# Attention weights scaled by their inverse sums on ScalarE instead of VectorE, in a two-block transformer kernel

### What does this kernel compute?

```python
# block 1: o_a = moba_attention(partial_rope(q_a), partial_rope(k_a), v_a)
s_own = jnp.einsum('hqd,hld->hql', q_c, k_own).astype(jnp.float32) * scale
s_own = jnp.where(k_pos[None, None, :] <= q_pos[:, None], s_own, NEG)
p = jax.nn.softmax(scores, axis=-1)
o = jnp.einsum('hql,hld->hqd', p_own, v_own)
# block 2: the MLA heads, beside 8 stick-breaking heads
s = (q_nope . k_nope + q_rope . k_rope) * mla_scale
w = jax.nn.softmax(jnp.where(causal, s, -jnp.inf), axis=-1)
o_m = jnp.einsum('bhqk,bhkd->bhqd', w, v_mla)
```

### Which lines change?

ScalarE gets the two scalings of head i-1, behind the exponentials of head i; VectorE keeps the inversion of the sums and signals it.

```diff
@@ attention_act
                     last.then_inc(S["exps"], 1)
                 if i >= 1:
                     h = i - 1
+                    b = sc_buf[h % 2]
+                    act.wait_ge(S["sums_inverted"], h0 + h + 1)
+                    nc.scalar.activation(b[:, 0:P], b[:, 0:P], ACT.Copy, scale=rsum[:, h, 0:1])
+                    nc.scalar.activation(b[:, P:3 * P], b[:, P:3 * P], ACT.Copy, scale=rsum[:, h, 1:2]).then_inc(S["weights"], 1)
                     act.wait_ge(S["weights_turned"], h0 + h + 1)
@@ attention_dve
                     dve.wait_ge(S["exps"], h0 + h + 1)
-                    dve_step(nc.vector.reciprocal(rsum[:, h, :], sums[:, h, :]))
-                    b = sc_buf[h % 2]
-                    nc.vector.tensor_scalar(b[:, 0:P], b[:, 0:P], rsum[:, h, 0:1], None, ALU.mult)
-                    nc.vector.tensor_scalar(b[:, P:3 * P], b[:, P:3 * P], rsum[:, h, 1:2], None, ALU.mult).then_inc(S["weights"], 1)
+                    nc.vector.reciprocal(rsum[:, h, :], sums[:, h, :]).then_inc(S["sums_inverted"], 1)
```

### Where does the old version spend its time?

The page is one execution under the profiler, slowest core; times in us unless marked ns, Lnnn a source line. Parts: engine busy times, 40 slices in busy tenths (PEclk is TensorE's granted clock), DMA queues, the critical chain, the costliest instruction groups (busy, mean ns, idle before and its releaser), DMA issues.

```text
span 1760.8 us, 24449 instructions
## 1 busy us (share of the span) xinstructions
PE 1551.6 (88%) x10051; PEld 911.4 (52%) x10051; DVE 571.4 (32%) x947; ACT 423.6 (24%) x634; POOL 90.7 (5%) x75
## 2 busy tenths in 40 slices
PE   3996897889769686899999999999999999999996
PEld 3975896868559465444343434343434343434345
DVE  4347477544542366521110101010101010101015
ACT  4233355444332234111111101011111111111115
POOL 2013102500000003100000000000000000000000
PEclk8997899989879858889999999999999999999998
DMA  6550351035424204649999999999999999999990
GB/s 210 191 192 1 107 182 49 3 97 191 143 75 147 76 20 171 249 187 428 429 429 428 429 428 429 428 428 428 429 428 428 429 429 427 428 429 429 429 418 37
DMA packets 67684, 497.97 MB, mean 283 GB/s; under 512 B 4496, under 2 KB 6560, under 8 KB 41424
## 3 DMA queue, kind: packets, MB, share of 16 engines
q1 hardware_dynamic: 66336, 494.14, 68.8%
q0 software_dynamic: 1296, 3.08, 0.6%
HBM read 496.15 MB, written 1.05 MB: 282 GB/s over the span
## 4 chain that ended last, share of the span: by engine, by line
DMA 39%; PE 19%; DVE 1%; issue 0%; ACT 0%; SPq 0%; DVEq 0%
DMA ring<-in_w_gu_dram 39%; PE ps L1350 10%; PE ps L1370 2%; PE ps L281 2%; PE ps L1608 1%; PE ps L1337 1%; PE ps L1378 1%; PE ps L1323 0%; PE ps L1364 0%; DVE ring_r L356 0%; PE ps L1420 0%; DVE ht L444 0%; DVE fm_r L468 0%; PE ps L1343 0%; DVE xs L1632 0%
## 5 line engine op out<-in xcount | busy, mean ns | idle before, releaser
L1350 PE MATMUL ps<-ring,zb 128*64 128x512 f32 x2080 | 463.7, 595 | 43.2 <-DMA ring<-in_w_gu_dram 43.2
L1350 PEld LDWEIGHTS ps<-ring,zb 128*64 128x64 f32 x2080 | 145.0, 137 | 342.9 <-issue 247.4
L1370 PE MATMUL ps<-ring,extra 128*64 128x512 f32 x1056 | 235.6, 599 | 0.0
L1583 DVE TENSOR_SCALAR extra<-ps 128x512 f32<-128x512 f32 x33 | 22.8, 691 | 587.3 <-PE ps L1350 587.3
L281 PE MATMUL ps<-ht_r,ring_r 128*128 128x256 f32 (+1 forms) x912 | 166.9, 285 | 8.9 <-POOLq L111 8.5
L356 DVE TENSOR_TENSOR ring_r<-ring,ring_r 128x4096 fp32r<-128x4096 f32 (+2 forms) x29 | 125.3, 4323 | 137.4 <-ACT ring_r L352 137.2
L281 PEld LDWEIGHTS ps<-ht_r,ring_r 128*128 128x128 f32 (+1 forms) x912 | 144.1, 194 | 9.3 <-DVEq L111 9.3
L352 ACT ACTIVATE ring_r<-ring 128x4096 fp32r<-128x4096 f32 (+2 forms) x33 | 117.2, 3553 | 129.2 <-DMA ring<-in_w_in_dram 84.1
L1370 PEld LDWEIGHTS ps<-ring,extra 128*64 128x64 f32 x1056 | 73.4, 137 | 138.6 <-issue 138.6
L1478 ACT ACTIVATE extra<-extra 128x512 f32<-128x512 f32 x33 | 20.8, 631 | 476.0 <-DVE extra L1583 476.0
L1337 PEld LDWEIGHTS ps<-pick_s,fm 128*128 128x128 bf16 x1632 | 101.2, 168 | 27.5 <-issue 27.5
(11 more groups left out here) (427 smaller groups left out, 1712.1 us busy)
## 6 DMA issues: line engine op xcount, KB each, us to landing
ring<-in_w_gu_dram SPq DMA_DIRECT2D x130, 2048.0 KB, 24.7
ring<-in_w_dn_dram SPq DMA_DIRECT2D x66, 2048.0 KB, 20.7
ring<-in_w_in_dram SPq DMA_DIRECT2D x23, 2048.0 KB, 9.6
ring<-in_w_branch_a_dram SPq DMA_DIRECT2D x2, 2048.0 KB, 8.4
ring<-in_w_branch_b_dram SPq DMA_DIRECT2D x2, 2048.0 KB, 7.9
ring<-in_w_out_dram SPq DMA_DIRECT2D x2, 2048.0 KB, 9.7
ring<-in_w_o_dram SPq DMA_DIRECT2D x2, 2048.0 KB, 8.9
ring<-in_w_ple_gate_dram SPq DMA_DIRECT2D x2, 2048.0 KB, 24.8
```

What stands on the lines that cost most here:

```text
L1350: last = pe.matmul(ps[64 * (n % 2):64 * (n % 2) + CAP, 4 + n // 2, :], xst[:, k, :], rows[k % 2][:, BANK * n:BANK * n + BANK], start=False ...
L1370: last = pe.matmul(ps[64 * n:64 * n + CAP, 6, :], act_t[:, j, 64 * c:64 * c + CAP], ring[:, 4 + c, D * j + BANK * n:D * j + BANK * n + BAN ...
L1583: nc.vector.tensor_scalar(glu, ps[:, 4, :], 7.0, None, ALU.min).then_inc(S["glu"], 1)
```

### How fast was the old version?

| what | value |
| --- | --- |
| time of the profiled execution / its span | 1762.66 us / 1760.8 us |
| first attention, from the first scores to the last head's output | about 142 to 190.5 us |
| second attention | about 624 to 664 us |
| exponentials of one head on ScalarE, first start to last read of the sum | 144.33 to 145.32 us (activations of 0.40 and 0.49 us, each with a 0.19 us read of the sum) |
| scaling of one head on VectorE | 0.29 and 0.35 us |
| granted TensorE clock 148 to 154, 161 to 166, 166 to 173, 180 to 190 us | 1.00, 0.56, 1.00, 0.70 |
| granted TensorE clock 188 to 240, 625 to 665 us | 1.00, 0.50 |
| wait of L1924 on TensorE between the end of one head's scaling and the next take, first attention | 1.30 us undisturbed, 2.28 us after each long scaling |
| share of the chain that ended last on the DMA of the expert weights | 39% |

### What was expected?

The first attention was taken as bound by a loop through all engines, the second by TensorE at half clock. 4.5 us gained less 2 us lost left 2.5 us, giving 1762.5 us, range 1755 to 1770.

### Faster or slower?

The kernel needs nearly the same time, 0.21% more.

The changed kernel takes 1768.80 us (median of 20 runs, 1765.08 to 1774.19), the kernel before 1765.57 us (20 runs, 1761.46 to 1769.90): ratio 1.0021, 95% interval 1.0012 to 1.0030, so 3.7 us slower. The forecast was 1762.5 us, faster.

What follows compares the result with a forecast made beforehand.

Steps and rivals of the forecast that it cites:

- First attention, forecast 4.5 us gained: First attention: 16 us of stalls and slow TensorE go, 11.5 us are added, so it ends 4.5 us earlier.
- The two long scalings that waited out GpSimd: First attention: VectorE scalings of 7.82 and 6.98 us instead of 0.29 should not stall on ScalarE; 14.2 us go.
- the head's loop: First attention: next head's exponentials and two ScalarE scalings join the loop; some 1.2 us more a head, 6 heads, 7 us.
- ScalarE's two weight splits: First attention: splits of 3.62 us now stand ahead of the scaling; about 2.3 us more each, 4.5 us.
- Second attention, forecast 2 us lost: Second attention: scaling 1.2 to 1.6 us later fits middle heads' slack, costs about 2 us at first and last heads.
- What remains ... passes through to the end: Stages behind the attentions: the remaining 4.5 - 2 = 2.5 us gain reaches the kernel's end.
- The strongest way to slower: First attention: TensorE stays at 1.2 GHz, wait 2.28 us a head, not 1.30; 7 us over 7 heads, kernel 1769.5 us.
- the largest chance: Whole kernel: a time within 0.5% of the kernel before, chance 0.70.

### Why was the prediction wrong?

**The main cause of the measured outcome.** In the second attention ScalarE's scaling makes TensorE wait at four heads, 2.7 us; and this lengthening brings a fall of TensorE's clock from 1.00 to 0.50 in the output products of the next stage, which then take 10.0 us instead of 5.3, and some 2 us more are lost behind them. With the change in the second attention alone the kernel took 0.38% (6.7 us) more than before; with it in the first attention alone, 0.17% (3.0 us) less; the sum is the 3.7 us measured, each part being known to some 2.5 us. That the clock is what costs is shown by the changed kernel with useless products in TensorE's waits of that stage: the clock stayed at 1.00 and the ratio to the kernel before went from 1.0021 to 0.9981.

**First attention, forecast 4.5 us gained: right.** The two long scalings that waited out GpSimd (7.82 and 6.98 us) went. Against that the head's loop grew from 3.62 to 4.67 us (forecast about 4.8), as it now runs through the next head's exponentials on ScalarE, and the second of ScalarE's two weight splits, which now stand ahead of a scaling, cost another 2.0 us (forecast 2.3). The two traces give 4.3 us. Of three other kernels with ScalarE scaling there one gave 4.3 us too and two 3.5 and 3.4 us, with a granted clock of 0.75 and 0.74 from 166 to 173 us.

**Second attention, forecast 2 us lost, at the first and last heads alone: right in mechanism, a little small.** TensorE waited 1.04, 0.35, 0.61 and 0.50 us at heads 0, 1, 6 and 7, 2.7 us in all with what hangs on them. With VectorE scaling at just these four heads the stage took what it did before, and the kernel's ratio was 0.9988 (0.9975 to 1.0002).

**"What remains ... passes through to the end": this step failed.** It took the stages behind the attentions for stiff, so that 2.5 us won would be 2.5 us at the end. The stages kept their order and their waits, but not their clock. The stretch ahead of the output products stood at 1.00 in both kernels with TensorE busy for 6.1 of 9 us, and whether it stayed there behind it hung on 2.7 us of lengthening in the second attention. Extra products put ahead of the second attention of the kernel before, which lengthened that stretch by 2.6 us with the scaling left on VectorE, brought the same fall: 9.9 us for the output products, and 8.3 us on the whole kernel.

**The strongest way to slower named the clock in the wrong place.** It was to stay at half through the first attention and cost 7 us there. It didn't: in the changed kernel the granted clock was 1.00 in the windows from 161 to 180 us, and VectorE's take of a head's output came 1.30 us after the end of ScalarE's scaling (158.57 + 0.49 = 159.06 us, take at 160.36), the same as undisturbed before. The size, 1769.5 us, came near the measured 1768.8 for another reason, so by luck.

The measured time lies in the forecast range and within 0.5% of the time before, to which the largest chance had been given; the direction was wrong.

The Trainium skill, page "TensorE: Matmul & The Clock Gate", section "What's actually happening", says that a gate passes the array's clock fully or at half, by how busy the engine has been of late. The traces agree: the 4 us windows over the products show 1.00 or 0.50, and with the extra products, which change nothing but TensorE's work in its waits, the fall went away.

**What stays open.** By what rule 2.7 us matter isn't settled here. Each kernel has one trace, though the medians of 12 to 20 runs go the way that the traces do. The kernel before was busy for the same 6.1 of 9 us and didn't fall. What sets the traces apart is where the work stood when the clock rose ahead of this stage: 9.7 us behind the copy-out of the second attention in the four kernels without the lengthening, none of which fell in the products, and 10.3 or 10.4 us in the four with it, three of which fell and the fourth not, as it had extra products in its waits. From the copy-out to the first output product all took 20.5 us (20.8 and 21.1 with extra products). So the same stage met the clock's rise 0.7 us earlier in its own course; that this decides is read from eight traces and not shown by a run that moves it alone. It is no later start as such, as the kernel with extra products ahead of its second attention reached the copy-out at 663.4 us and fell, and the kernel before at 664.3 us and didn't. Nor is TensorE's waiting inside the second attention excluded as the cause: all the kernels with the lengthening had 1.7 to 2.5 us of it, and none of the others.

The clock also differs from trace to trace where nothing was changed. The stages between the attentions took 428.4 us in the kernel before and 424.9 us in the one with extra products ahead of the second attention, whose code is the same up to there. In the expert stage the latter lost 3.3 us, with a granted clock of 0.74 between 780 and 800 us against 0.92 before. The changed kernel with extra products stood 4.1 us ahead of the kernel before with them at the end, of which 1.3 us were there at the router and 2.6 us came in the expert stage.

### What carries over to other kernels?

A move of work between engines is costed in each loop by itself: the same edit won 3.0 us where it took VectorE out of GpSimd's way and lost 6.7 us where TensorE was the limit and waited for it at the ends of the loop, 2.7 us of it by the waits and the rest by the clock behind them. Where TensorE runs at full clock in a stage in which it often waits, a gain or loss of a few us ahead of it need not pass through one to one; look for such stages behind the change and give them a term, here some 4 to 7 us. A difference of 0.2% in a kernel with many short stages may hang on this alone, and a few products of constants in the waits are a cheap way to find out. Such products are not a plain delay, though: here 5.6 us of them lengthened the stretch by 2.6 us, as the granted clock stood at 0.99 instead of 0.50 for the 7 us behind them.

### What did the runs show of the hardware that was not expected?

- A VectorE `tensor_scalar` on SBUF data that takes 0.29 us took 7.82 and 6.98 us beside a GpSimd subtraction of 128x4096, ending with it within 0.1 us, while in the changed kernel VectorE's maxima (0.29 us) and a masking out of PSUM (0.55 us) kept their usual lengths during that subtraction.
- The same scaling costs 0.39 and 0.49 us on ScalarE (128x128 and 128x256) and 0.29 and 0.35 us on VectorE.
- In three kernels a lengthening of 2.6 to 2.8 us ahead of a stage in which TensorE was busy for some 6 of 9 us was followed by half clock in the 24 matmuls behind it, about 10.0 us instead of 5.3. In the four kernels without it they ran at full clock, and so they did in one with it whose waits were filled with products.
- Thirteen 128x128 fp32 products of constants at half clock took 5.6 us, and from 626 to 633 us, right behind them, the granted clock was 0.99 instead of 0.50.
